# A trunk layer on 8 cores: x loaded on the weights' queue, u writes one unit later, attention in 100 steps with later copies and norms

**Profiler page.** One profiled execution on the slowest core, in us unless ns is written; L12 is line 12 of the kernel. 1 busy time (PEld: TensorE's weight loads), 2 busy tenths in 40 slices (PEclk: granted clock), 3 DMA queues, 4 the chain that ended last, 5 costly groups with the idle time before them and its releaser, 6 DMA issues.

```text
span 1028.4 us, 16111 instructions; the slowest of 8 cores (1020.4 to 1028.4 us)
## 1 busy us (share of the span) xinstructions
PE 890.0 (87%) x5732; PEld 478.0 (46%) x5732; DVE 344.2 (33%) x635; ACT 435.0 (42%) x748; POOL 74.6 (7%) x96
## 2 busy tenths in 40 slices
PE   1267999999999988878887778697899999999995
PEld 0122555555544563343544445344346555554455
DVE  2003312122103245744265564533652222210306
ACT  3125511111124655663676787668651111112332
POOL 1100000100000024533000001000000000000000
PEclk9988999999999999988999999999999999999998
DMA  9991088885810188116401003804007752451103
GB/s 174 168 209 38 16 134 126 133 131 94 142 28 1 43 133 154 72 48 130 79 2 33 10 2 65 142 1 65 18 1 123 124 82 36 77 91 24 60 23 123
DMA packets 21821, 81.15 MB, mean 79 GB/s; under 512 B 4336, under 2 KB 7792, under 8 KB 14960
## 3 DMA queue, kind: packets, MB, share of 16 engines
q0 software_dynamic: 11136, 62.98, 37.7%
q1 hardware_dynamic: 10608, 17.13, 5.0%
HBM read 132.60 MB, written 10.49 MB: 139 GB/s over the span
## 4 chain that ended last, share of the span: by engine, by line
PE 70%; ACT 10%; DMA 7%; issue 6%; DVE 6%; ACTq 0%; DVEq 0%; POOL 0%; SPq 0%; POOLq 0%
PE ps L494 20%; PE ps L447 16%; PE ps L455 16%; DMA xTs<-xT 4%; DMA ring<-up 3%; PE ps L658 3%; PE ps L619 3%; PE ps L565 3%; PE ps L631 2%; ACT R L970 2%; ACT R L767 2%; PE ps L646 2%; DVE SC L1060 1%; PE ps L586 1%; PE ps L428 1%
## 5 line engine op out<-in xcount | busy, mean ns | idle before, releaser
L494 PE MATMUL ps<-R,ring 128*128 128x512 bf16 (+1 forms) x1248 | 238.0, 346 | 0.0
L447 PE MATMUL ps<-R,ring 128*128 128x512 bf16 (+1 forms) x1056 | 218.9, 348 | 12.3 <-ACT R L767 6.9
L455 PE MATMUL ps<-R,ring 128*128 128x512 bf16 (+1 forms) x1056 | 214.6, 347 | 0.0
L776 ACT ACTIVATE SC<-ps 128x512 f32<-128x512 f32 (+1 forms) x132 | 69.4, 526 | 279.3 <-PE ps L447 275.4
L1067 DVE TENSOR_TENSOR R<-ps,SC 128x512 bf16<-128x512 f32 (+1 forms) x132 | 79.5, 602 | 295.6 <-PE ps L455 259.5
L494 PEld LDWEIGHTS ps<-R,ring 128*128 128x128 bf16 x1248 | 122.3, 98 | 104.7 <-issue 3.5
L447 PEld LDWEIGHTS ps<-R,ring 128*128 128x128 bf16 x1056 | 103.4, 99 | 104.5 <-issue 22.8
L455 PEld LDWEIGHTS ps<-R,ring 128*128 128x128 bf16 x1056 | 103.8, 98 | 88.8 <-issue 3.6
L805 ACT ACTIVATE SC<-ps 128x512 bf16<-128x512 f32 (+1 forms) x72 | 37.9, 527 | 138.1 <-PE ps L494 117.7
L1042 DVE TENSOR_TENSOR SC<-R,SC 128x512 f32<-128x512 f32 (+1 forms) x72 | 43.4, 621 | 145.3 <-ACT SC L735 141.1
L658 PE MATMUL ps<-R 128*128 128x129 bf16 x800 | 63.9, 220 | 30.8 <-ACT R L970 15.5
(11 more groups left out here) (116 smaller groups left out, 598.1 us busy)
## 6 DMA issues: line engine op xcount, KB each, us to landing
ring<-up POOLq DMA_DIRECT2D x22, 1024.0 KB, 16.3
ring<-wmod POOLq DMA_DIRECT2D x18, 1024.0 KB, 12.6
ring<-dn POOLq DMA_DIRECT2D x8, 1408.0 KB, 12.4
yT<-xTs SPq DMA_DIRECT2D x16, 256.0 KB, 2.0
ring<-wc POOLq DMA_DIRECT2D x4, 768.0 KB, 17.9
vout<-R SPq DMA_DIRECT2D x10, 256.0 KB, 2.0
xTs<-xT SPq DMA_DIRECT2D x8, 256.0 KB, 6.3
xTs<-xT SPq DMA_DIRECT2D x2, 1024.0 KB, 26.4
```

Of the source, the lines that this page charges most:

```text
L447: mm = e.matmul(bank(q % 3, NB[b]), lhsT=w[:, k, 128 * mm_:128 * mm_ + 128], rhs=uB[b][:, k, :], start=(k == 0), stop=(k == 7))
L455: mm = e.matmul(bank(3 + q % 3, NB[b]), lhsT=w[:, k, 256 + 128 * mm_:256 + 128 * mm_ + 128], rhs=uB[b][:, k, :], start=(k == 0), stop=(k = ...
L494: mm = e.matmul(bank(g % 3, NB[b]), lhsT=w[:, k, col:col + 128], rhs=rhs[b][:, k, :], start=(k == 0), stop=(k == nk - 1))
L776: e.activation(out=sil[:, q % 2, 0:NB[b]], in_=bank(q % 3, NB[b]), func=AF.Silu).then_inc(AC.sem, AC("silu", s, q))
```

**Starting point.**

| | us |
|---|---|
| median of 3 executions (lowest, highest) | 1029.63 (1029.02, 1121.89) |
| the profiled execution | 1029.93 |
| its span on the slowest core (core 0), first to last instruction | 1028.4 |
| spans of the 8 cores | 1020.4 to 1028.4 |
| PE busy, ACT, DVE, POOL | 890.0, 435.0, 344.2, 74.6 |

**Task.**

```python
u = rmsnorm(x, g_pre) * (1 + scale) + shift;  x = x + 0.5 * gate * rmsnorm(swiglu(u, f1u, f1d), g_post)   # sub-layer 0
u = rmsnorm(x, g_pre) * (1 + scale) + shift                                                               # sub-layer 1
q, k, v, bg, cg, xc = split(u @ w_in)           # q, k, v: 512 wide (4 heads x 2 maps x 64; v 4 x 128), rest 512 each
p_i = softmax(q_i k_i^T / 8), i = 0, 1          # samples: rope on q, k; keys = 512 cached + 1024 own
o = rmsnorm((p_0 - lam * p_1) @ v, g_sub) * 0.8 # lam = exp(l0.l1) - exp(l2.l3) + 0.2
x = x + gate * rmsnorm(concat(o, bg * short_conv(cg * xc)) @ w_o, g_post)
# sub-layer 2 as sub-layer 0; shift, scale, gate = silu(cond) @ w_mod + b_mod
```

**Patch.** It has these parts.

- Start: POOL issues x. The order on its queue is x0 (two loads of four tiles), pieces 0 to 4, x1 (two loads), pieces 5 and 6, x2, `perm`, `ident`, piece 7 on. POOL no longer waits for x; SP keeps `cst`, `lam` and `gsub`. The memsets stand ahead of the pieces.
- Query/key/value: u of block 1 is written one unit later (behind `qk` of the next number), the squares of block 2 and PE's statistics for them one and two units later, `rn_of` of block 2 behind unit 15, and DVE's eight normalised tiles behind flush 15; the update of x in block 2 is in the units 8 to 11 instead of 7 to 10. Queries go into one tile QT: one addition on POOL, one copy on ACT, no zero fill.
- Attention: the 256-query units have one step with both chunks, so there are 100 steps. A convolution copy stands one step after the unit's last part, and the next task in the step after that, as before. `close` follows 2 steps after every unit, the small norm 3 steps later (6 for the 256-query block), `close2` (DVE's `norm` before) one more; a transpose takes three steps of the plan instead of two. On DVE the turn copy and the convolution work stand ahead of `close2` and `close`. With this plan the last convolution unit ends in step 94, the modulation pieces stand in steps 101 to 104, behind the last step (99), and the transposes in 22, 25, 36, 39, 49, 52, 62, 65, 76, 86, 98.
- Small: the factors 1/1024 and 1/128 in the roots are taken into eps and the coefficients (x 32, 16, sqrt 128); `le` and the lambda step come later; two tiles each of o, ss and rstd; y, bgS, zbs, OcA lie elsewhere.

```diff
             def sp_prog(e):
-            for c in range(8):
-                e.dma_start(out=xT[:, c, 0:512], in_=xT_d[c, :, 0:512]).then_inc(d_x[0][c], 16)
-            e.wait_ge(d_ring[4], 16)
-            for b in (1, 2):
...
+            e.wait_ge(d_ring[0], 32)
             e.dma_start(out=gsub[:], in_=gsub_d).then_inc(d_gsub, 16)
             def pool_prog(e):
-            e.wait_ge(d_x[0][3], 16)
-            for n in range(4):
+            load_x(0, 0)
+            load_x(0, 1)
+            e.memset(ones[:], 1.0).then_inc(PO.sem, PO("ones"))
...
+            for n in range(5):
                 load(*PIECES[n])
+            load_x(1, 0)
+            load_x(1, 1)
+            load(*PIECES[5])
+            load(*PIECES[6])
+            load_x(2, 0)
+            load_x(2, 1)
...
-                if w == 0:
-                    for m in range(2):
...
+                e.tensor_tensor(out=(QT, KT)[w][:, h, lo:hi], in0=cost[idx % 2], in1=sint[idx % 2],
+                                op=ALU.add).then_inc(PO.sem, PO("rope", idx))
...
             def qkv():   # ACT
-                            if b == 0:
-                                u_of(1, 1, [idx])
-                            if 8 <= idx < 12:
-                                sqx_of(1, 2, idx - 8, idx - 7)
...
+                            if 1 <= idx <= 7:
+                                u_of(1, 1, [idx - 1])
+                            if idx == 7:
+                                u_of(1, 1, [7])
+                            if 9 <= idx < 13:
+                                sqx_of(1, 2, idx - 9, idx - 8)
...
             def qkv():   # PE
-                            if b == 1 and idx == 11:
+                            if b == 1 and idx == 13:
                                 pre(1, 2, 0, 4)
-                            if b == 1 and idx == 13:
+                            if b == 1 and idx == 15:
                                 pre(1, 2, 4, 8)
             # the planner
-            for ci in range(12 if b < 2 else 2):
+            for ci in range(12 if b < 2 else 1):
...
+        close_at = {ends[un] + (0 if un == LAST else 2): un for un, (b, h) in enumerate(aunits)}
+        norm_at = {n + (1 if un == LAST else 6 if aunits[un][0] == 2 else 3): un for n, un in close_at.items()}
+        close2_at = {n + (0 if un == LAST else 1): un for n, un in norm_at.items()}
+        turn_due = {un: ends[un] + (13 if b == 2 else 11) for un, (b, h) in enumerate(aunits)}
...
-                n += 2
+                n += 3
...
-                cv_end[n - 1] = u_
+                cv_end[n] = u_
                 n += 1
             def attention():   # DVE
+                lam_ops()
...
-                    if n in close_at:
-                        close(close_at[n])
-                    if n in norm_at:
-                        norm(norm_at[n])
                     if n in turn_at:
                         turn_copy(turn_at[n])
-                    if todo and n not in close_at:
+                    if todo:
...
+                    if n in close2_at:
+                        close2(close2_at[n])
+                    if n in close_at:
+                        close(close_at[n])
```

More of the change, by code:

```diff
@@ L56 @@
 NJ0 = 2
-PARTS = ([3, 3, 2], [4, 4])
+PARTS = ([2, 3, 3], [4, 4])
 def _pieces():
@@ L266, in _build @@
         LAST = len(aunits) - 1
[L267 to L282, removed]
-                n += 2
+        close_at = {ends[un] + (0 if un == LAST else 2): un for un, (b, h) in enumerate(aunits)}
+        norm_at = {n + (1 if un == LAST else 6 if aunits[un][0] == 2 else 3): un for n, un in close_at.items()}
+        close2_at = {n + (0 if un == LAST else 1): un for n, un in norm_at.items()}
+        turn_due = {un: ends[un] + (13 if b == 2 else 11) for un, (b, h) in enumerate(aunits)}
+        task_at, cv_end, turn_at = {}, {}, {}
+        n, turns, todo, mods = 0, list(range(LAST)), list(range(9 * NJ0, 36)), [0, 1, 2, 3]
+        while todo or mods or turns:
+            if turns and turn_due[turns[0]] <= n:
+                turn_at[n] = turns.pop(0)
+                n += 3
             elif todo:
                 u_, k0 = todo.pop(0), 0
-                for p in cvparts[NB[u_ % 3]]:
+                for p in PARTS[0 if u_ % 3 < 2 else 1]:
                     task_at[n] = ("conv", u_, k0, k0 + p)
@@ L289, in _build @@
                     n += 1
-                cv_end[n - 1] = u_
+                cv_end[n] = u_
                 n += 1
-            elif mods and not (wait_turns and turn_due[wait_turns[0]] <= n + 4):
+            elif mods and not (turns and turn_due[turns[0]] <= n + 4):
                 for i in mods:
@@ L641, in emit_s @@
                     e.wait_ge(AC.sem, AC["exp", n - 2])
-                for m in range(2):
-                    dst = bank(2 * (n % 2) + m, NB[b])
-                    lo, hi = BLK[b]
-                    r0 = 64 * m
-                    mm = e.matmul(dst, lhsT=KT[r0:r0 + 64, h, kc0:kc0 + 128], rhs=QT[m][r0:r0 + 64, h, lo:hi], start=True, stop=True,
-                                  skip_group_check=True)
+                lo, hi = BLK[b]
+                for cc in range(1 if b < 2 else 2):
+                    for m in range(2):
+                        r0 = 64 * m
+                        mm = e.matmul(bank(2 * (n % 2) + m, NB[b], 256 * cc),
+                                      lhsT=KT[r0:r0 + 64, h, kc0 + 128 * cc:kc0 + 128 * cc + 128], rhs=QT[r0:r0 + 64, h, lo:hi],
+                                      start=True, stop=True, skip_group_check=True)
                 mm.then_inc(MM.sem, MM("s", n))
@@ L653, in pv @@
                 e.wait_ge(AC.sem, AC["exp", n])
[L654 to L660 removed]
+                for cc in range(1 if b < 2 else 2):
+                    for i in range(2 * nt):
+                        m, t_ = i // nt, i % nt
+                        if ci == 0 and cc == 0 and i % 3 == 0 and un > 0 and i // 3 < (3 if aunits[un - 1][0] < 2 else 2):
+                            e.wait_ge(DV.sem, DV["oc", un - 1, i // 3])
+                        at = 512 * m + 256 * cc + 128 * t_
+                        mm = e.matmul(bank(4 + i // 3, 129, 129 * (i % 3)), lhsT=PT[:, n % 3, at:at + 128],
+                                      rhs=Vaug[:, vt + cc, h, 0:129], start=(ci == 0 and cc == 0 and i % 3 == 0),
+                                      stop=(ci == nch - 1 and (b < 2 or cc == 1)), skip_group_check=True)
                 mm.then_inc(MM.sem, MM("pv", n))
@@ L982, in attention @@
                     e.wait_ge(d_kout[i], 16 * 6)
-                for n in range(NT2):
+                for n in range(NT3):
                     if n < NS:
@@ L987, in attention @@
                         conv_evac(cv_end[n])
-                    if n in anorm_at:
-                        norm(anorm_at[n])
-                for n in range(NT2, NS + 20):
-                    if n in anorm_at:
-                        norm(anorm_at[n])
+                    if n in norm_at:
+                        norm(norm_at[n])
             e.wait_ge(d_cst, 16)
@@ L1125, in qkv @@
                 e.memset(Vaug[:, :, :, 128:129], 1.0).then_inc(DV.sem, DV("vone"))
-                for idx in range(24):
+                for idx in range(16):
                     b, h, w = units[idx]
@@ L1141, in qkv @@
                         xn_of(1, 1, [idx])
-                    if idx in (7, 8, 9, 10):
-                        x_of(0, 2, [2 * idx - 14, 2 * idx - 13], ycF)
-                    if idx == 14:
-                        xn_of(1, 2, range(2))
-                    if idx == 15:
-                        xn_of(1, 2, range(2, 8))
+                    if 8 <= idx < 12:
+                        x_of(0, 2, [2 * idx - 16, 2 * idx - 15], ycF)
+                flush(15)
+                xn_of(1, 2, range(8))
+                for idx in range(17, 24):
+                    flush(idx - 1)
                 flush(23)
```

154 lines of the change are left out of this document (63 added, 91 removed).

**Effect.** Faster: a run takes 3.7% less time than it did.

The change takes the median from 1029.64 to 991.53 us (4 executions each, 991.35 to 991.99): ratio 0.9633 to the kernel before, 95% interval 0.9614 to 0.9651. The forecast was 993.4. Some executions of several kernels were disturbed on one die; they are left out of the ratios and of the medians given with them.

What follows compares the result with a forecast made beforehand. TensorE (PE), busy 890 of 1028.4 us, was taken as the bound, so only its waits could be won. Terms 15 + 9 + 14 - 1.5 = 36.5 us off the profiled 1029.93 gave 993.4 us, range 981 to 1011.

Steps and rivals of the forecast that it cites:

- Start: First stretch, up to block 1's first unit: x on the weights' queue makes it start 15 us earlier; bounds -20 and 17.
- Wins by order alone: Loads at the start: all issuers share the same 16 DMA engines, so the change moves no byte faster; only order gains.
- Rival B: Start: x comes slower on POOL's queue, 6.8 us for 1 MB, taking 13.6 of the 15; 1007.0 us, chance 0.12.
- Rival E: Start: reordering does nothing because piece 5 comes late by as much as x1 did; 1008 us, chance 0.04.
- Query/key/value: Query/key/value stage: u one unit later, squares ahead and single query copies gain 9 us; bounds 0 and 12.
- Beside other work: 0: Query/key/value stage: POOL's rope additions and its two zero fills run beside other work, so changing them gains 0.
- Rival C: Query/key/value stage: DVE sets the head time, so the gain there is 0; 1002.4 us, chance 0.08.
- Attention: Attention stage: later convolution copies 12 net of early norms, plus 2 for fewer steps, gain 14 us; bounds -4 and 22.
- Rival A: Attention: bank 7 or the norms take the place of the copies, gain 0 there; 1007.4 us, chance 0.15.
- Four steps fewer: Attention: 256-query units take one step of 1.1 us of ACT instead of two of 0.69; gain 2 us.
- Rival D: Attention: each unit's norm holds ACT for w us over 12 units, cancelling the gain; 1007.4 + 12w us, chance 0.03.
- End of attention: Behind the last attention step: modulation pieces run there and output weights land late; loss of 1.5 us, between 0 and 7.

Runs made afterwards that it cites:

- x1_behind_piece5: Kernel after the change with piece 5 moved ahead of the loads of x1 on the same queue; 985.11 us, ratio 0.9548 to the kernel before.
- order_and_norm: Kernel after the change with piece 5 asked ahead of x1 and the 512-query units' small norm 5 steps behind the close instead of 3; 984.38 us.
- steps_104: Kernel after the change with each 256-query unit in two steps of one chunk again, 104 steps, plan by the same rules; 1006.46 us, ratio 0.9770.

**Why the prediction was right, and where its steps were not.**

The sum was 36.5 us against the profiled execution and 37.9 came (1029.93 to 991.99). By stage, as mean of the cores, it was 38.3. Start came out 2.6 under its term, the other two main terms 1.7 and 2.8 over, so that the sum is nearer than its parts is in part luck. The terms:

- **Start, 15 forecast, 12.4 measured** (1.3 + 11.1). The mechanism was right, and the wait of PE changed from squares to ring<-up as forecast. The first block-1 unit had its last operand at 81.42, forecast near 81. That landmark was met by two misses that cancel: the squares started at 67.82 and not at 65.7, since piece 5 came 0.9 us late and the two units behind it took longer, and the way from there to the operand was 1 us shorter than before (13.6 against 14.6). The forecast took the slowest core of before, where the gain is 14.3; as mean of the cores the same point came 12.5 earlier. The forecast named the wait for piece 5 and left it as a given; x1_behind_piece5 shows that it costs 6.4.
- **The queue.** "Wins by order alone" is the step that failed here: of the 10.6 us that x on SP's queue costs, 4.3 stay when it is asked for early. The second MB of x0 took 24.4 us behind the first. The Trainium skill (DMA: Bandwidth & Descriptors, "Issuing engines are not separate DMA queues") has the DMAs of all issuers interleave on the same 16 engines. The trace agrees that they share the engines. The share is far from even: three weight pieces of 2 MB landed in those 24.4 us, beside 1 MB of x. Rival B, x slower on POOL's queue, did not show: the 2 MB of x1 were there some 7 us behind piece 4, forecast 6.8, where B had 13.6. Rival E fell with the wait of 3.7 us for piece 5.
- **Query/key/value, 9 forecast, 10.7 measured.** Writing u one unit later was put at 6.7 and gave 5.5: one head in block 0 still takes 7.15. The single copy was put at 1.3, and the waits for the half copies are 1.4. The POOL additions were put at 0. "Beside other work: 0" is the step that failed: the half additions slow DVE, PE waits 1.2 us for it, and the two undone together cost 3.7 in the stage. What is left, 1.5, stands for squares and edge, forecast 1.0. Rival C fell: DVE did not set the head time at 8.
- **Attention, 14 forecast, 16.8 measured.** The copy one step later was put at 12 with the cost of early norms taken off, some 16 without, and undone it costs 15.8 in the stage. Norms three steps behind the close were put at a loss of 4.3; moved back they give 3.2 in the stage. The norm's wait for DVE is 5.9 us inside the attention and 12.6 with the last unit's. The prediction had named more than 5 us as a sign of being wrong; the sign came, and the time held. Rival A fell: no part waits for bank 7. Four steps fewer were put at 2. This is the step that failed: taken back alone it costs 16.6 us of attention, since the norms are only three steps behind the closes and the plan of 104 steps puts an output copy or convolution work ahead of the closes. With norms 5 steps behind, the same four steps cost 4.7 us of attention (146.9 against 142.2 in order_and_norm) and give 1.6 back behind it (53.8 against 55.4). The terms were summed as if each stood alone; the copies' gain exists only together with either the single step or the late norm. Rival D, a norm that holds ACT, was put at 3 in 100; its mechanism is what steps_104 shows, short of its size.
- **End of attention, a loss of 1.5 forecast and measured**, but by luck, not for the reason given. The output weights did not hold PE (no wait for them at 624.59). The forecast had 3.8 us of modulation matmuls under an idle time of 3.60 and the rest from late weights. They took 5.6 us, from 618.99 to the projection at 624.59, with 2.04 us among them in which PE waited for nothing that the profile shows, and the first two tiles behind them took 2.8 us more than before. Against that stand the 3.60 us and the slow third and fourth tile of before, 2.5 us, which are gone. With the modulation matmuls inside the attention (steps_104) that stage is 53.9 instead of 55.5.

**To carry to other kernels.**

On a queue that is full from the start, where a load stands is what decides when it lands: list the consumers in order of time and give the queue the same order, weights and activations alike. An engine that serves a tight ring of waits should not carry an operation whose input ends in the same step; one step later can be worth all of it. And when several edits of a schedule meet in one step, price them in pairs: undo one with the others in place, as the sum of lone terms can be right while its parts are not.

**What the hardware showed that was not expected.**

- Two loads of 1 MB asked for together at 1.5 us on SP's queue, beside weights on POOL's, were there at 18.98 and 43.40; the next four issues of SP took 12.34 us (30.95 to 43.29) where two took 0.96 before.
- An addition of POOL over 64 partitions takes 1334 ns, over 128 partitions 1271.
- Two multiplications of DVE (128 x 256, operands in SBUF) took 0.75 us with POOL idle and 2.06 beside two half additions of POOL.
- Behind 5.6 us of matmuls of two columns the granted clock was 0.76 in a window of 14 us, and 16 matmuls of 512 columns took 6.46 us instead of 3.62.
- Stops of up to 4.7 us cost more than their length: with them attention was 14.8 us longer, 9.4 of it idle time and 5.4 longer matmuls. The granted clock was 0.91 and 0.77 in two windows with these stops, 1.00 and 0.97 in the same windows without.
